# A hybrid decoder layer: attention, routing and experts in one block, six p @ w_ple_proj tiles behind routing, the last projection in halves, and new orders in the first pass and the last stage

## The edit

The attention block's engine programs become functions that are called at the head of the experts' block, so that one block boundary goes. Six instead of five p @ w_ple_proj tiles are made behind routing, and buffers are placed anew so that nothing of one overlaps what the other still reads. In the last tile's projection the pooled quarter of the first half comes before the last unit's values, the pooled quarter of the second half next; its transposes, copies and squares are done in halves, and ScalarE's cast of w_ple_proj and its table load no longer wait for the projection. The first expert's first gate chunk multiplies x_hi with both parts of the weights before x_lo. The last stage has a second PSUM bank for the p @ w_ple_proj tiles and combines tile 1 right behind tile 0. In the first pass the weights' splits come ahead of the row statistics, and the second tile's split too.

```diff
-PP0 = 5
+PP0 = 6
 # first pass, ScalarE (VectorE alike with split_x_lo, split_w_lo)
                 split_x_hi(0)
-                split_w_hi(0, 0)
-                split_w_hi(0, 1)
+                for k in range(KD):
+                    split_w_hi(0, k)
+                split_x_hi(1)
                 stats(0)
-                for k in range(2, KD):
-                    split_w_hi(0, k)
...
-                    if i + 1 < NP:
+                    if 0 < i < NP - 1:
                         split_x_hi(i + 1)
 # order behind the last unit of the attention
-        tail = [("piece", (T_ALL - 1, k)) for k in range(1, 5)] + [("rows", T_ALL - 1), ("piece", (T_ALL - 1, 6))]
-        plan, act_plan, dve_plan = plan + tail, act_plan + tail, dve_plan + tail
+        tail = [("piece", (T_ALL - 1, k)) for k in range(1, 5)] + [("rows", T_ALL - 1), ("rows2", T_ALL - 1), ("piece", (T_ALL - 1, 6))]
+        act_plan, dve_plan = act_plan + tail, dve_plan + tail
+        plan = plan[:-2] + tail[:1] + plan[-2:] + [tail[2], tail[1]] + tail[3:]
 # TensorE
+                    if j == T_ALL - 1 and k < 5:
+                        n = (k - 1) // 2
+                        if k == 1:
+                            begin("h0")
+                        if k == 2:
+                            pe.wait_ge(attn_copied, T)
+                        pooled = k in (1, 3)
+                        for kk in range(4):
+                            lhs = mixp[:, kk, T * P:(T + 1) * P] if pooled else mixT[T % 2][:, kk, :]
+                            ins = pe.matmul(bank(j, f"h{n}"), lhs, w_out[:, kk + (4 if pooled else 0), n * CHUNK:(n + 1) * CHUNK],
+                                            start=(pooled and kk == 0), stop=(not pooled and kk == 3))
...
+                elif what in ("rows", "rows2"):
+                    in_halves = arg == T_ALL - 1
+                    pe.wait_ge(m_ready, 2 * arg + (1 if in_halves and what == "rows" else 2))
+                    ks = range(KD) if not in_halves else range(KD // 2) if what == "rows" else range(KD // 2, KD)
 # ScalarE, behind routing's inputs
                         act.activation(pT_hi[:], pT_raw[:], ACT.Copy).then_inc(p_hi, 1)
-                    elif what == "piece" and arg == (T_ALL - 1, 4):
                         act.wait_ge(s_wp, 16)
-                        act.wait_ge(w_done, fills[T_ALL - 1, "h1"] + 1)
                         act.activation(wp_hi[:], wp_raw[:], ACT.Copy).then_inc(p_hi, 1)
                         act.activation(h_rs[:, 1, 0:1], h_sq[:, 0:1], ACT.Sqrt)
 # one block: each engine's attention part becomes a function (att_sp, att_pool, att_pe, att_act, att_dve)
-        with nc.Block() as block:
-            @block.tensor
-            def _(pe):
+        def att_pe(pe):
...
             @block.tensor
             def _(pe):
+                att_pe(pe)
...
+                pe.wait_ge(pp_copied, PP0)
                 transpose_x(0, 1)
+                pe.wait_ge(xhi_ready, 1)
+                pe.wait_ge(hi_ready, 1)
+                for k in range(KC):
+                    pe.matmul(p_g[:], x_hi[0][:, k, :], w_hi[0][:, k, :], start=(k == 0), stop=False)
+                pe.wait_ge(lo_ready, 1)
+                for k in range(KC):
+                    pe.matmul(p_g[:], x_hi[0][:, k, :], w_lo[0][:, k, :], start=False, stop=False)
                 pe.wait_ge(xlo_ready, 1)
-                for j, c in enumerate(GATE):
-                    multiply(pe, c, 0, j, j)
+                for k in range(KC):
+                    ins = pe.matmul(p_g[:], x_lo[0][:, k, :], w_hi[0][:, k, :], start=False, stop=False)
+                ins.then_inc(chunk_used, 1)
+                multiply(pe, GATE[1], 0, 1, 1)
 # VectorE, first expert
+                dve.wait_ge(pp_done, PP0)
+                dve.wait_ge(s_hm[0], 32 * 5)
+                for j in range(2):
+                    split_lo(dve, j, 0, j, j)
                 copy_x(0, 0)
-                for j in range(4):
+                for j in range(2, 4):
                     split_lo(dve, j, 0, j, j)
 # last stage
+        def pp_bank(T):
+            return p_gt if T == PP0 + 1 else p_pp
...
             def pp_product(T):
-                if T > PP0:
-                    pe.wait_ge(pp_copied, T)
+                if T == PP0 + 1:
+                    pe.wait_ge(y_a, E_ALL)
+                if T > PP0 + 1:
+                    pe.wait_ge(pp_copied, T - 1)
...
-            split_lo(0, range(KD))
+            split_lo(0, range(6))
...
             combine(0, 0, 1)
-            split_lo(1, range(3))
+            split_lo(0, range(6, KD))
+            split_lo(1, range(1))
             norm(0, 0)
-            split_lo(1, range(3, KD))
+            combine(1, 1, 1)
+            split_lo(1, range(1, 4))
+            norm(1, 1)
+            split_lo(1, range(4, KD))
```

More of the change, by code:

```diff
@@ L595, in _ @@
                 split_x_lo(0)
-                split_w_lo(0, 0)
-                split_w_lo(0, 1)
+                for k in range(KD):
+                    split_w_lo(0, k)
+                split_x_lo(1)
                 stats(0)
-                for k in range(2, KD):
-                    split_w_lo(0, k)
                 dve.wait_ge(s_const, 16 * N_CONST)
@@ L872, in build @@
                     fills[j, name] = len(fills)
-            if what in ("turn", "rows"):
+            if what in ("turn", "rows", "rows2"):
                 turns_to[what, arg] = n_turns
@@ new lines, in att_sp @@
+        def att_sp(sp):
+            sp.dma_start(g_ffn[:], A["g_ffn_bc"]).then_inc(s_c2, 16)
+            sp.dma_start(wp_raw[:].rearrange("p k n -> p (k n)"), A["w_ple_proj"]).then_inc(s_wp, 16)
+            sp.dma_start(c3[:], A["c_route"]).then_inc(s_c3, 16)
+            sp.dma_start(tri_f[:], A["c_tri"]).then_inc(s_c3, 16)
+            sp.wait_ge(s_hm[1], 32 * 4)
+            sp.wait_ge(h_ss, T_ALL - 1)
+            sp.wait_ge(at_done, turns_to["rows", T_ALL - 2] + 1)
+            sp.dma_start(pT_raw[:].rearrange("p k n -> p (k n)"), A["p_T0"]).then_inc(s_pt, 16)
+            sp.wait_ge(sc_done, len(units))
+            load_part(sp, slice(0, 1), 0, w_g[0], s_wg[0])
+            load_part(sp, slice(0, 1), 1, w_u[0], s_wu[0])
+            sp.wait_ge(o_done, len(units))
+            load_part(sp, slice(0, 1), 2, w_d[0], s_wd[0])
+            sp.wait_ge(w_done, fills[T_ALL - 1, "h1"] + 1)
+            sp.wait_ge(a_done, len(units))
+            sp.wait_ge(at_done, turns_to["turn", len(units) - 1] + 1)
+            load_part(sp, slice(1, 2), 0, w_g[1], s_wg[1])
+            load_part(sp, slice(1, 2), 1, w_u[1], s_wu[1])
+            load_part(sp, slice(1, 2), 2, w_d[1], s_wd[1])
+            sp.wait_ge(rs_ready, 2)
+            with nc.allow_non_contiguous_dma(reason="the last 16 columns of each row"):
+                sp.dma_start(m_dram.rearrange("(t p) n -> p t n", p=P)[:, :, D:MW], h_rs_rows[:]).then_inc(s_rs, 16)
+            for T in range(PP0):
+                sp.wait_ge(pp_copied, T + 1)
+                r = pp_rows(T)
+                sp.dma_start(pp_dram[T * P:(T + 1) * P, :][r, :], y_sb[T % 2][r, :]).then_inc(s_pp[T % 2], 16)
@@ new lines, in att_pool @@
+        def att_pool(pool):
+            for j in range(2):
+                pool.dma_start(x_r[j][:], A["x_all"][bass.ts(jobs[j], P), :]).then_inc(s_xr[j], 16)
+            for what, arg in plan:
+                if what == "rows":
+                    j = arg
+                    T = jobs[j]
+                    pool.wait_ge(m_ready, 2 * j + 2)
+                    pool.wait_ge(h_ss, j + 1)
+                    pool.dma_start(h_dram[T * P:(T + 1) * P, :], h_sb[j % 2][:]).then_inc(s_hm[j % 2], 16)
+                    pool.dma_start(m_dram[T * P:(T + 1) * P, 0:D], m_sb[j % 2][:]).then_inc(s_hm[j % 2], 16)
+                    if j + 2 < len(jobs):
+                        pool.dma_start(x_r[j % 2][:], A["x_all"][bass.ts(jobs[j + 2], P), :]).then_inc(s_xr[j % 2], 16)
+            pool.wait_ge(w_done, fills[T_ALL - 1, "h1"] + 1)
+            pool.wait_ge(at_done, turns_to["turn", len(units) - 1] + 1)
+            pool.memset(x_g[0][:], 0.0).then_inc(xg_zero, 1)
+            pool.memset(x_g[1][:], 0.0).then_inc(xg_zero, 1)
+            pool.wait_ge(s_hm[0], 32 * 5)
+            pool.wait_ge(s_hm[1], 32 * 4)
+            pool.wait_ge(s_rs, 16)
+            pool.wait_ge(xg_zero, 2)
+            pool.wait_ge(slots_ready, 1)
+            for e in range(2):
+                pool.indirect_dma_start(out=x_g[e][:], out_offset=None, in_=m_dram,
+                                        in_offset=bass.IndirectOffsetOnAxis(ap=m_idx[:, e:e + 1], axis=0),
+                                        bounds_check=ROWS - 1, oob_is_err=False).then_inc(s_xg[e], 16)
@@ new lines, in att_pe @@
+        def att_pe(pe):
+            for what, arg in plan:
+                if what == "scores":
+                    t, hp, g, blocks, w = unit(arg)
+                    if arg >= 2:
+                        pe.wait_ge(sig_done, arg - 1)
```

(177 more changed lines are left out.)

537 lines of the change are left out of this document (165 added, 372 removed).

## What the kernel has to compute

```python
q, k, v, u = project(h, ...)                     # RMSNorm, then h @ w_in
attn = stick_breaking(q, k, v, ...)              # 8 heads x 64
pool = pool_mix(u, ...)
h = h + concat(attn, pool) @ w_out               # "last projection" is that of the last row tile
m = rmsnorm(h, g_ffn)
# routing: top-1 of 4 groups, top-2 of 8 experts in it; experts: 32
h = h + sum_of_2(gate * (silu(m @ w_gate[e]) * (m @ w_up[e])) @ w_down[e])
gate = sigmoid(rmsnorm(h, g_ple) @ w_ple_gate)
h = h + gate * (p @ w_ple_proj)                  # p: 256 wide
```

## The kernel as it stood

| | before |
|---|---|
| median time | 1349.74 us |
| the profiled execution's own time | 1345.15 us |
| its span | 1343.3 us |
| mean granted TensorE clock | 0.986 |
| TensorE busy | 1281.3 us (95%) |
| VectorE busy | 868.8 us (65%) |
| ScalarE busy | 781.0 us (58%) |
| GpSimd busy | 202.6 us (15%) |
| moved by DMA | 329.54 MB, mean 245 GB/s |

### Its profile

How to read it: one execution, slowest core, us unless ns; L and a number is a source line. 1 busy time by engine, 2 the same in 40 slices (tenths; PEclk the granted TensorE clock), 3 DMA queues, 4 the chain that set the end, 5 groups by cost and what they waited for, 6 DMA issues and landing times.

```text
span 1343.3 us, 18289 instructions
## 1 busy us (share of the span) xinstructions
PE 1281.3 (95%) x6686; PEld 940.0 (70%) x6686; DVE 868.8 (65%) x791; ACT 781.0 (58%) x890; POOL 202.6 (15%) x207
## 2 busy tenths in 40 slices
PE   7999999999999999886999999999999999997998
PEld 3777676774565566555777788777788777875786
DVE  5434511123545667555898888888888888877554
ACT  5334421123355567435778778778778777776543
POOL 3001100000000000001123332223332222210000
PEclk9999999989999999987999999999999999999999
DMA  7765757461111111195799999999999999973641
GB/s 288 262 238 203 270 183 225 157 227 48 48 48 47 48 48 48 56 409 192 291 370 379 389 373 380 374 377 371 390 375 368 367 368 370 373 265 118 223 181 66
DMA packets 63004, 329.54 MB, mean 245 GB/s; under 512 B 12447, under 2 KB 12735, under 8 KB 48974
## 3 DMA queue, kind: packets, MB, share of 16 engines
q1 hardware_dynamic: 44510, 278.14, 53.5%
q0 software_dynamic: 18432, 50.56, 10.3%
HBM read 308.03 MB, written 37.64 MB: 257 GB/s over the span
## 4 chain that ended last, share of the span: by engine, by line
PE 50%; DVE 2%; ACT 1%; issue 1%; ACTq 0%; DVEq 0%
PE p_y L1363 5%; PE p_y L1369 4%; PE p_y L1364 4%; PE p_g L1363 4%; PE p_g L1369 4%; PE p_g L1364 4%; PE p_u L1363 4%; PE p_u L1364 4%; PE p_u L1369 4%; PE p_xe L1960 2%; PE p_gt L1753 2%; PE p_gt L1754 2%; PE p_gt L1755 2%; PE p_ht L1974 2%; PE p_nt L1701 1%
## 5 line engine op out<-in xcount | busy, mean ns | idle before, releaser
L1352 DVE TENSOR_TENSOR w_lo<-w_gate,w_hi 128x2048 fp32r<-128x2048 f32 x64 | 146.5, 2292 | 32.8 <-ACT w_hi L1348 32.8
L1352 DVE TENSOR_TENSOR w_lo<-w_down,w_hi 128x2048 fp32r<-128x2048 f32 x64 | 146.4, 2287 | 12.3 <-ACT w_hi L1348 12.3
L1148 DVE TENSOR_TENSOR_SCAN keep<-keep 128x512 f32<-128x512 f32 (+3 forms) x96 | 88.6, 964 | 86.9 <-ACT beta L1075 86.9
L1352 DVE TENSOR_TENSOR w_lo<-w_up,w_hi 128x2048 fp32r<-128x2048 f32 x64 | 143.5, 2284 | 0.0
L1348 ACT ACTIVATE w_hi<-w_down 128x2048 fp32r<-128x2048 f32 x64 | 122.4, 1912 | 0.0
L1348 ACT ACTIVATE w_hi<-w_up 128x2048 fp32r<-128x2048 f32 x64 | 122.2, 1910 | 0.0
L1348 ACT ACTIVATE w_hi<-w_gate 128x2048 fp32r<-128x2048 f32 x62 | 118.5, 1912 | 0.0
L1363 PE MATMUL p_g<-w_hi,xeT_hi 128*128 128x512 f32 x256 | 104.1, 407 | 2.5 <-DVE xeT_lo L2074 2.5
L1363 PE MATMUL p_y<-w_hi,hiddenT_hi 128*128 128x512 f32 x256 | 104.1, 407 | 2.1 <-DVE hiddenT_lo L2100 2.1
L418 PE MATMUL p_z<-w_in_hi,xT_hi 128*128 128x512 f32 x256 | 104.7, 409 | 0.0
L1363 PE MATMUL p_u<-w_hi,xeT_hi 128*128 128x512 f32 x256 | 102.8, 402 | 0.0
(11 more groups left out here) (290 smaller groups left out, 2519.6 us busy)
## 6 DMA issues: line engine op xcount, KB each, us to landing
w_gate<-in_w_experts SPq DMA_DIRECT2D x32, 2048.0 KB, 12.5
w_up<-in_w_experts SPq DMA_DIRECT2D x32, 2048.0 KB, 15.4
w_down<-in_w_experts SPq DMA_DIRECT2D x32, 2048.0 KB, 8.0
v_sb<-in_cache_kT SPq DMA_DIRECT2D x64, 256.0 KB, 6.7
w_in_raw<-in_cache_v SPq DMA_DIRECT2D x64, 256.0 KB, 3.8
xT_raw<-in_xT_all POOLq DMA_DIRECT2D x16, 512.0 KB, 5.9
y_loaded<-expert_rows SPq DMA_DIRECT2D x8, 1024.0 KB, 6.9
x_res<-in_x_all POOLq DMA_DIRECT2D x9, 512.0 KB, 5.3
```

What stands on the lines that cost most here:

```text
L1148: ins = dve.tensor_tensor_scan(out=row, data0=row, data1=row, initial=first, op0=ALU.mult, op1=ALU.bypass)
L1352: dve.tensor_tensor(out=w_lo[slot][:], in0=chunk_of(c, par), in1=w_hi[slot][:], op=ALU.subtract).then_inc(lo_ready, 1)
```

## Expected

The prediction took TensorE, 95% busy, to bound the kernel almost everywhere. It summed 10 us at the seam, 5 us in the last stage and 0 in the first pass to 15 us, forecasting 1336 us, range 1329 to 1343 us.

## Timing with the edit

The kernel needs nearly the same time, 0.47% less.

| | before | after |
|---|---|---|
| median time | 1350.64 us (14 runs) | 1344.92 us (14 runs) |
| ratio, with its 95% interval | 1 | 0.9953 [0.9939, 0.9966] |
| the profiled execution's own time | 1345.15 us | 1339.78 us |
| its span | 1343.3 us | 1338.0 us |
| mean granted TensorE clock | 0.986 | 0.985 |

The change takes 0.47% off, 5.7 us between the medians. The forecast was 1336 us with a range of 1329 to 1343 us: the way was right, the size was not. Both profiled executions lie some 5 us under the median of their kernel, so stages are compared here over several traces where that matters.

A forecast was written before the change was run, and what follows sets the result against it.

The forecast's parts named there:

- TensorE's idle stretches at the seams: Whole kernel: TensorE is 95% busy, so the change can only win where it stands idle or runs at the lower clock.
- the block boundary goes: End of the first block: TensorE stands 7.0 us; without a boundary the first expert's transposes come about 3 us sooner.
- the last projection gives 4.5 us: Ahead of routing: pooled quarters, halves and ScalarE's earlier cast and table load hide waits, about 4.5 us towards the gather.
- an overlap "a little": Around the gather: terms overlap a little, as stores share DMA queues with 6 MB of weights and may end last.
- its rival: Slow side: stores land no sooner, TensorE awaits six copies at lower clock, later statistics delay the second pass; near 1353 us.
- the sixth p @ w_ple_proj tile fills idle time: Behind routing, ahead of the first expert's transposes: the sixth tile fills idle time; one tile less in the last stage.
- the x_hi products first hide 1.2 of 2.5 us: First expert's first gate chunk: x_hi products first hide about 1.2 us of the 2.5 us wait.
- the clock gives back 1.5 us: First 12 us of the experts, clock 0.64: a shorter idle stretch brings back some clock, taken as 1.5 us.
- The seam between attention and experts in all, 10 us forecast: From the last projection into the first expert: boundary, projection, x_hi order and clock together give 10 us.
- the last stage gives 5 us: Last stage: one tile less, second bank, earlier combine remove most of two waits and a 2.8 us product; 5 us counted.
- the first pass changes nothing: First pass: it is paced by the weights' arrival, so its new order counts 0.

## Looking back

### Why the prediction was wrong

The forecast's steps added up to 15 us less, and 1336 us was forecast; measured were 5.7 us less, 1344.9 us against 1350.6 us (ratio 0.9953 [0.9939, 0.9966]). The main cause is the DMA queues around routing. The second expert's 6 MB of weights are issued at 586 us, behind the first expert's 6 MB, and keep the DMA engines at a share of 0.96 or more until 608 us. Behind them stand the 72 KB of row scales (12.3 us to landing), which the gather needs, and the stores of the p @ w_ple_proj tiles, whose two buffers ScalarE needs back (it waited 9.8 us, TensorE after it 4.1 us). What other engines gained ahead of that was waited away there: in six kernels with those 6 MB ahead of them the scales were issued 26.8 to 33.0 us behind the attention's last copy of transposed weights, and landed 38.8 to 40.3 us behind it whatever the issue. With 4 MB of those weights issued behind the first four stores and the gathers, and nothing else changed, they landed 30.3 us behind it and the kernel took 1336.9 us, ratio 0.9888 [0.9873, 0.9903], by the ratios 8.8 us less. The kernel before was not run with its weights held back; in its trace the scales landed at 605.9 us and the slots' rows were ready at 608.5 us only, so there the gather did not wait for them.

- **That TensorE's idle stretches at the seams are where time can be won: right.** The expert stage, from the second expert's transposes to the copy of the last expert's result, took 583.4 us before and 583.1 us after.
- **That the block boundary goes (7.0 us of waiting, 3 of them gained): the mechanism was right.** The wait at the block's end is gone. From the gather's issue to the transposes it took 7.8 and 9.7 us in two traces with the boundary, and 4.7 us in two without it, one with the old order of the last projection and one with the 4 MB of weights held back. In the changed kernel it still took 7.7 us: what ends last in the boundary's place is ScalarE's copy of the sixth p @ w_ple_proj tile, 1.1 us ahead of the transposes, and that copy hangs on the stores.
- **That the last projection gives 4.5 us, "all of it on the chain to the gather": this is the step that failed.** Up to the router logits it gives even more: from the attention's last aT copy (ScalarE's copy of the last unit's transposed attention weights) to the logits 24.4 us became 18.9, 5.5 us less. But the chain to the first expert did not run through the logits alone: behind the same copy the gather went out at 40.2 us instead of 43.0, 2.8 us sooner, as the scales had not landed. With this part of the change taken back, the logits came 6.0 us later behind the aT copy, the transposes 0.3 us later (48.1 us against 47.9), and the kernel stood at a ratio of 0.9930 [0.9912, 0.9947], no slower. The prediction named the shared queues as an overlap "a little" and as its rival; they were the bound.
- **That the sixth p @ w_ple_proj tile fills idle time: wrong.** Its product and its copy stand last ahead of the transposes. With five tiles again, the rest of the change kept, the ratio is 0.9921 [0.9907, 0.9934], below that of the changed kernel, the transposes come 45.8 us behind the aT copy and not 47.9, and the last stage takes 127.4 us against 127.3: the product that the sixth tile saves there fitted into the 3.5 us in which TensorE waits for the first tile's rows.
- **That the x_hi products first hide 1.2 of 2.5 us: right.** The waits there are 1.2 and 0.3 us, so 1.0 us is hidden.
- **That the clock gives back 1.5 us: about right.** From the first to the second expert's transposes 12.3 us became 8.5 us in one trace and 9.5 us in another of the same seam; less the 1.0 us above, 1.8 to 2.8 us. The granted clock in 618 to 630 us rose from 0.64 to 1.00 in the first and 0.86 in the second. With five tiles that stretch took 10.5 us at 0.78, so one trace does not fix this term.
- **The seam between attention and experts in all, 10 us forecast:** from the last aT copy to the second expert's transposes, two traces with the old seam took 63.1 and 65.6 us, two with the new one 56.3 and 59.3 us, 6.6 us less on the mean. With the weights out of the way it is 50.6 us, 13.8 us less.
- **That the last stage gives 5 us: mis-sized, 3.0 us at most** (130.3 to 127.3 us from the copy of the last expert's result to the end). Of six traces with the new order four took 127.2 to 127.4 us and two 129.9 and 130.2 us, against 130.3 and 131.1 us with the old one. The waits for ScalarE's copies are gone, but TensorE's waits for the rows of the tiles that it transposes, of which most of 3.8 us was to go, grew to 5.7 us: it waits 3.5 us for the first tile, whose expert rows VectorE itself awaited for 1.7 us. TensorE's clock behind that wait is at its half level, 1.2 GHz (granted clock 0.50 from 1222.5 to 1224.5 us): the transposes took 1.97 us against 1.03 before the change, the samples' first 16 products 3.51 us against 1.92.
- **That the first pass changes nothing: nearly right.** The new order alone on the kernel before stands at 1.0004 [0.9993, 1.0015]. The traces have the end of the first block about 2.5 us later with it, the times allow 2.0 us at most. How much it costs within that is open; so is which of its waits does it.
- **The sum:** 6.6 us at the seam between attention and experts and 3.0 us at most in the last stage, less 2.0 us at most for the first pass. The ratio's interval allows 4.6 to 8.2 us.

On the queue, the Trainium skill ("DMA: Bandwidth & Descriptors", section "Queues, rings and completion order") states that the descriptors of one queue are consumed in ring order on each DMA engine. The traces agree: the same 72 KB took 12.3 us behind the second expert's 6 MB and 3.4 us when 4 MB of them were issued later. The same page ("Issuing engines are not separate DMA queues") says that transfers issued from different engines run on the same 16 DMA engines and interleave. The traces agree here too: the gather, issued from GpSimd, took 13.0 us to land when the sync engine's 4 MB were under way and 4.7 us when they were held back.

### What to carry to other kernels

Before time that is won on an engine is added up, ask what stands in the DMA queue between that engine and the next stage: a small store or a gather issued behind megabytes of prefetched weights can land about when they have landed, as here, and a two-buffer ring hands that wait back to the engines. Hold back the prefetch that is needed last, and hold it back behind the gather as well as behind the stores; moving it behind one of the two only moves the wait (0.9941 against 0.9888 here). Work put into an idle stretch is free only if it does not end last there, and saves something only if the place that it came from had no idle time of its own.

### What the runs showed of the hardware that was not expected

- The issue of one 32 KB store of the p @ w_ple_proj tiles took the sync engine 6.95 us, 7.56 us and 6.92 us in the three kernels in which it came 11.5 to 11.7 us behind the issue of the last of the second expert's 6 MB. It took 1.4 us at most where it came 14.9 to 15.6 us behind it, and where 4 MB of the weights were held back. In all of them the 72 KB of row scales went out right ahead of it. Not only a transfer's landing, its issue can be held up; by what is not shown.
- The trace of before shows the full TensorE clock at 160 to 175 us and at 320 to 332 us where the seven others have 0.66 to 0.77. The second stretch lies in the prompt's attention, which no edit changes there: from the end of the first block to the last copy of transposed attention weights it took 281.5 us in that trace and 283.3 to 283.9 us in the others. Two traces of one stage can differ by 2 us with no change to it.
